# The order of the buffers in SBUF: `small` behind `PB`, then `spare`, the constants and the parameters

## The chip, the cores and the metric

The kernel runs on one core of one Trainium2 chip. The metric is the device time of one execution in microseconds (us). The kernel before has a median of 3994.82 us over three runs (3994.07 to 3999.71). A measurement of this kernel tells a difference of about 0.2%, some 8 us.

## The reference

Two blocks run one after the other on 512 latent tokens of width 1024; the first block also carries 256 context tokens. All values are float32.

```python
def first_block(x, c, ctx, ...):                 # two layers
    for l in range(2):
        h  = modulate(rmsnorm(x), ...);  hc = modulate(rmsnorm(cx), ...)
        mix, mix_c = token_mixers(h, hc, w_in[l], ...)   # neighbourhood attention, gated scan, conv
        x = x + gate * (mix @ w_out[l])
        x = x + gate * expert_choice_ffn(modulate(rmsnorm(x)))   # 16 experts, each takes 64 (+32) tokens
        ...                                              # layer 0: the same for cx

def swiglu(h, w_in, w_out):
    g, u = split(h @ w_in, 2)                    # 1024 -> 2 x 2816
    return (silu(g) * u) @ w_out                 # 2816 -> 1024

def second_block(x, c, ...):                     # two layers
    for layer in range(2):
        x = x + 0.5 * g1 * swiglu(modulate(rms_norm(x)), ffn_w_in[layer, 0], ffn_w_out[layer, 0])
        x = x + g2 * attention(modulate(rms_norm(x)))    # layer 0 differential, layer 1 forgetting
        x = x + 0.5 * g3 * swiglu(modulate(rms_norm(x)), ffn_w_in[layer, 1], ffn_w_out[layer, 1])
    return rms_norm(x, final_g)
```

## The kernel before

Activations lie transposed: 128 features on the partitions, tokens along the row. All weights come from HBM as 800 tiles of 128 x 1024 float32 (512 KB), in the order of their use, into `ring`, a buffer of eight slots. SyncE's queue loads tile g into slot g mod 8 as soon as tile g - 8 is used.

A float32 product is made of three passes of TensorE on values of type float32r. Each weight tile is split: ScalarE writes its rounded part `high` with a cast (`split_high`, L800), VectorE writes the rest `low` in place into the ring slot (`split_low`, L804). The activations are split in the same way beforehand, into two parts x = 0 and x = 1. For each of the eight blocks k of a tile TensorE multiplies `high` with both activation parts, 16 matmuls that the document calls the high pass; then `low` with part 0 alone, 8 matmuls, the low pass (`passes`). Each matmul loads its 128 x 128 weights again. In the profile a matmul stands as `psum<-moving,weights`: `psum<-H_r,small_r` has the activations in `H` moving and weights in `small`. Names that end in `_r` are the same buffers seen as float32r.

Where the high part goes:

- `project` (first two tiles L776 and L784 of `first_pair`, the others L847), `residual` (L1001) of the second layer and of block two: the two halves of `small` in turn, one tile each.
- `project_rows` (L934), where the weights move and the activations are loaded as weights: the same halves of `small`.
- `swiglu`, the four feed-forward stages (up L2279, down L2292): in turn the first half of `small` and 1024 columns of `PB` that begin at a multiple of 128 bytes (`swiglu_weights`). In each stage tile after tile alternates: an even tile has `high` in `small`, an odd one in `PB`; the low pass always reads the tile's ring slot.
- `experts` (L2047, L2066): weight tiles move from `PB`, `H` and the ring; the gathered tokens, loaded as weights, lie in `small` (rounded part) and `H` or `PB` (rest), 96 columns in layer 0, 64 in layer 1.

Products on latent tokens alone have matmuls of 512 columns. In layer 0, and for part of layer 1, latent and context tokens go together: a matmul of 512 columns and one of 256 in turn. The text calls these passes wide.

SBUF is laid out by a chain of allocations, each rounded up to 32 bytes. `X` begins at byte 16512 of each partition, 129 times 128. `X`, `H`, `ring` and `PB` have 24576, 32768, 32768 and 94208 bytes, all multiples of 128, so each of them begins at a multiple of 128. Behind `PB` stand `par` (3376 bytes), `con` (5132), `modc` (720), `modn` (576), `coef` (256), `spare` (8192), `lbc` (96), `tiny` (128), `small` (8192) and `picks` (192).

Of the kernel before, what the change touches and what calls it, by code (L numbers as in the profile page):

```python
# [52 lines left out]

SLOTS = 8
TILE = KT * P
LAMBDA_INIT = 0.2


# [14 lines left out]
def param_columns():  # L73

    at, col = {}, 0
    for name, n in [
        ("norm1", 16), ("norm2", 16), ("b_mod", 96), ("qn", 2), ("kn", 2),
        ("lb", 12), ("hgn", 2), ("conv", 12), ("ada_b", 144), ("norm_g", 48), ("kv_b", 16), ("kv_g", 8),
        ("final_g", 8), ("subln", 1), ("fgate_b", 1), ("rel", 8), ("lam", 4), ("router", 256), ("fgate_w", 128), ("fgate_pad", 48), ("cond", 16),
    ]:  # L80
        at[name] = col
        col += n
    return at, col


PCOL, N_PARAM = param_columns()


def const_columns():
    at, col = {}, 0  # L90
    for name, n in [("ident", P), ("ones", P), ("blk", P), ("iota", NLAT), ("ctx0", 1),
                    ("causal", P), ("masks", 2 * P), ("eps", 1), ("eps12", 1)]:
        at[name] = col
        col += n
    return at, col


CCOL, N_CONST = const_columns()
# [109 lines left out]
def build(nc, wtile, wmod, wshift, conds, params, consts, rope, onehot, biases, x_in, out, dbg=None, dbg_name="X", upto=99, limit=10 ** 9):  # L208
    with ExitStack() as ctx:
        def sb(name, n):  # L210
            return ctx.enter_context(nc.sbuf_tensor(name, [P, n], F32))

        at_byte = {}
        def sb_split(name, n):
            at_byte[name] = (-(-nc.sbuf_base // 32) * 32, n)
            return sb(name, n)

        X = sb_split("X", KT * NTOK)
        H = sb_split("H", 8192)
        ring = sb_split("ring", SLOTS * TILE)  # L220
        PB = sb_split("PB", 23552)
        par = sb("par", N_PARAM)
        con = sb("con", N_CONST)
        modc = sb("modc", 2 * 72 + 36)
        modn = sb("modn", 2 * 72)
        mods, cur = (modc, modn), [0]
        coef = sb("coef", 64)
        spare = sb("spare", 2048)
        lbc = sb("lbc", 24)
        tiny = sb("tiny", 32)  # L230
        small = sb_split("small", 2048)
        picks = sb("picks", 48)
        rb = spare[:, 0:NTOK]

# [17 lines left out]
        inputs_in = sig("inputs_in")  # L252
# [32 lines left out]
        params_in = sig("params_in")  # L285
# [43 lines left out]
        COND = [quarters(PB[:, N_PT * NTOK + i * D:N_PT * NTOK + (i + 1) * D]) for i in range(3)]  # L329
        MOD_WIN = [quarters(T[:, a:a + TILE]) for T, a in ((H, 6144), (H, 7168), (PB, 21504), (PB, 22528))]  # L330
        COND_FFN = Xv[:, 0:4, NLAT:NTOK]
        MOD_FFN = [quarters(spare[:, 0:TILE]), quarters(spare[:, TILE:2 * TILE]), Xv[:, 4:8, NLAT:NTOK]]

        def slot(g):
            return ring[:, (g % SLOTS) * TILE:(g % SLOTS + 1) * TILE]

# [33 lines left out]

        first_tiles = lambda i: PB[:, 2048 + 2 * i * TILE:2048 + 2 * (i + 1) * TILE].rearrange("p (t n) -> p t n", t=2)
        SCALE_W = [first_tiles(i) for i in range(4)]
        SHIFT_W = [first_tiles(4 + i) for i in range(4)]

        @block.sync
        def _(sp):
            def scales(i):
                sp.dma_start(SCALE_W[i], wmod[N_SHIFT + 2 * i:N_SHIFT + 2 * i + 2].rearrange("t p n -> p t n")).then_inc(scale_in[i].sem, 16)

            def shifts(i):  # L380
                sp.dma_start(SHIFT_W[i], wshift[2 * i:2 * i + 2].rearrange("t p n -> p t n")).then_inc(shift_in[i].sem, 16)

            def rows(i):
                sp.dma_start(X[:, 2 * i * NTOK:2 * (i + 1) * NTOK], x_in[:, 2 * i * NTOK:2 * (i + 1) * NTOK]).then_inc(x_in_part[i].sem, 16)
            sp.dma_start(PB[:, N_PT * NTOK:N_PT * NTOK + 2 * D], conds[:, 0:2 * D].broadcast_to([P, 2 * D])).then_inc(cond_loaded.sem, 16)
            sp.dma_start(par[:, :], params).then_inc(params_in.sem, 16)
            scales(0)
            shifts(0)
            sp.dma_start(con[:, :], consts).then_inc(inputs_in.sem, 16)
            scales(1)  # L390
            shifts(1)
            rows(0)
            scales(2)
            shifts(2)
            rows(1)
            scales(3)
            shifts(3)
            rows(2)
            rows(3)
            for g in range(SLOTS):  # L400
                sp.dma_start(slot(g), wtile[g]).then_inc(loaded[g], 16)

            def refill(i, count):
                for j in range(count):
                    g = j + i * SLOTS
                    sp.wait_ge(tile_used, g - SLOTS + 1)
                    src = wtile[g] if isinstance(g, int) else wtile[bass.ds(g, 1)].rearrange("o p n -> (o p) n")
                    sp.dma_start(slot(j), src).then_inc(loaded[j], 16)
            with sp.Fori(1, n_stream // SLOTS) as i:
                refill(i, SLOTS)  # L410
            refill(n_stream // SLOTS, n_stream % SLOTS)
# [116 lines left out]
        class LoadedSquares:  # L528
# [55 lines left out]
            def loads(self, eng):  # L584
                eng.wait_ge(rel_ready.sem, 1)
                A(eng, nc.scalar.activation(LAM[1], bank[5][:, 0:2], ACT.Exp))
                A(eng, nc.scalar.activation(LAM[2][:, 0:1], LAM[1][:, 0:1], ACT.Copy, bias=-LAMBDA_INIT, scale=-1.0))
                nc.scalar.activation(LAMBDA, LAM[1][:, 1:2], ACT.Identity, bias=LAM[2][:, 0:1])
# [29 lines left out]
        class Squares:  # L618
# [4 lines left out]
            def __init__(self, updated, with_ctx, buffers, banks=(6, 7), last=(1, 1), by_part=False, freed=None, moved=None, taken=0):  # L623
                self.taken = taken
                self.updated, self.buffers, self.banks, self.freed, self.moved = updated, buffers, banks, freed, moved
                self.parts = token_parts(with_ctx)
                self.direct = [KT - last[w] for _, _, w in self.parts]
                order = [(k, w) for w in range(len(self.parts)) for k in range(KT)] if by_part else [(k, w) for k in range(KT) for w in range(len(self.parts))]
                self.order, self.place = order, {x: i for i, x in enumerate(order)}
                self.adds = [(k, w) for k, w in order if 1 <= k < self.direct[w]]  # L630
                self.added = {x: i for i, x in enumerate(self.adds)}
                self.b_ready, self.b_added, self.b_sum = square_ready.reserve(len(order)), square_added.reserve(len(self.adds)), squares_summed.reserve(1)
                self.total = [spare[:, 1280 + a:1280 + b] for a, b, w in self.parts]
# [13 lines left out]
            def early(self, eng, k):  # L647
                for _, _, w in self.parts:
                    self.one(eng, k, w)
# [136 lines left out]

        def weight_parts(g0, n, high=lambda j: small_R[:, (j % 2) * TILE:(j % 2 + 1) * TILE], ahead=2, settled=None):

            low = lambda g: ring_R[:, (g % SLOTS) * TILE:(g % SLOTS + 1) * TILE]
            hi0, lo0 = high_ready.reserve(n), low_ready.reserve(n)

            def split_high(eng, j):
                filled(eng, g0 + j)
                if j >= ahead:
                    eng.wait_ge(tile_used, g0 + j - ahead + 1)
                elif settled is not None:
                    eng.wait_ge(tile_used, settled)
                nc.scalar.copy(high(j), slot(g0 + j)).then_inc(high_ready.sem, 1)  # L800

            def split_low(eng, j):
                eng.wait_ge(high_ready.sem, hi0 + j + 1)
                nc.vector.tensor_tensor(low(g0 + j), slot(g0 + j), high(j).bitcast(F32), ALU.subtract).then_inc(low_ready.sem, 1)  # L804

            def passes(eng, j):

                eng.wait_ge(high_ready.sem, hi0 + j + 1)
                yield high(j), (0, 1)
                eng.wait_ge(low_ready.sem, lo0 + j + 1)  # L810
                yield low(g0 + j), (0,)

            def halves(eng, j):
                eng.wait_ge(high_ready.sem, hi0 + j + 1)
                eng.wait_ge(low_ready.sem, lo0 + j + 1)
                return high(j), low(g0 + j)
            return split_high, split_low, passes, halves
# [1668 lines left out]
        def differential(weights, normed, taken):  # L2486
# [51 lines left out]
            def bounds(eng, g):  # L2538
                eng.wait_ge(out_squared.sem, b_sq + 2 * g + 2)
                nc.vector.tensor_scalar(col(1, g), col(0, g), 2.0 ** 116, (1.0 - LAMBDA_INIT) * 2.0 ** -6, ALU.is_lt, ALU.mult)  # L2540
                nc.vector.tensor_scalar(col(2, g), col(0, g), BIG, None, ALU.min)
# [338 lines left out]
```

## Time and profile before

| | |
|---|---|
| three runs, median | 3994.82 us |
| profiled execution | 4002.6 us, of it the span of the trace 4000.8 us |
| TensorE matmul busy | 3690.5 us (92%) |
| VectorE, ScalarE, GpSimd busy | 2344.1, 1753.6, 316.1 us |
| chain that ended last | PE 84%, DVE 7%, ACT 5% |
| granted TensorE clock, mean | 0.936 |

The chain that ended last is followed back from the last instruction, at each step to what released it. Busy time of matmuls overlaps: a matmul's record lasts longer than the time until the next one starts. The pace is therefore read from starts: the start of one group of matmuls to the start of the next, divided by the matmuls between.

### The profile page before, as it was taken

The page shows a single profiled execution, that of the slowest core. Times are in us where ns is not written, and L with a number is a line of the kernel's source. Part 1 is how long each engine was busy: PE and PEld are TensorE (multiplying, and loading weights), DVE is VectorE, ACT ScalarE, POOL GpSimd, SP SyncE. Part 2 cuts the span into 40 slices and gives each one's busy share as a digit, 9 for nine tenths or more (in the row PEclk, how much of TensorE's full clock was granted, in tenths as well). Part 3 has the DMA queues.
Part 4 walks back from the last instruction along what each step waited for, and adds up shares of the span by engine and source line. Part 5 has one row for each costly group of instructions (what it writes and reads, how often), then busy time and mean ns, then how long its engine had stood idle before and what let it go on. Part 6 is the DMA issues. An engine that isn't in the chain of part 4 may idle for free.

```text
span 4000.8 us, 51814 instructions
## 1 busy us (share of the span) xinstructions
PE 3690.5 (92%) x19440; PEld 2851.3 (71%) x19440; DVE 2344.1 (59%) x3576; ACT 1753.6 (44%) x2843; POOL 316.1 (8%) x411
## 2 busy tenths in 40 slices
PE   8997997998999597998999997999999999889998
PEld 7885575666788364556887775787877878657877
DVE  7865836886874857886774327566233332564332
ACT  3336635887333745885222328322223222453222
POOL 0110010110211000000220000111000000000001
PEclk9998597999999577999999998999999999999999
DMA  7562024996654025994874320476223223302222
GB/s 274 176 182 66 2 74 161 362 355 225 222 193 127 1 72 186 363 365 170 290 269 150 101 95 6 149 233 229 95 84 127 96 94 104 139 27 90 95 95 74
DMA packets 167006, 622.25 MB, mean 156 GB/s; under 512 B 19660, under 2 KB 21237, under 8 KB 165629
## 3 DMA queue, kind: packets, MB, share of 16 engines
q1 hardware_dynamic: 118384, 433.15, 30.7%
q0 software_dynamic: 44160, 158.10, 12.3%
q10 hardware_dynamic: 4238, 27.90, 1.8%
q8 instruction: 154, 2.52, 0.3%
q14 instruction: 70, 0.57, 0.1%
HBM read 598.30 MB, written 17.88 MB: 154 GB/s over the span
## 4 chain that ended last, share of the span: by engine, by line
PE 84%; DVE 7%; ACT 5%; issue 2%; DMA 2%; SPq 0%; ACTq 0%; POOL 0%; DVEq 0%; POOLq 0%; PEldq 0%
PE psum L2279 23%; PE psum L2292 12%; PE psum L847 12%; PE psum L2047 8%; PE psum L934 5%; PE psum L2066 4%; PE psum L1001 4%; PE psum L776 3%; PE psum L784 1%; PE psum L1242 1%; PE psum L1232 1%; PE psum L2003 1%; PE psum L1519 1%; PE psum L1529 1%; DVE ring_r L804 1%
## 5 line engine op out<-in xcount | busy, mean ns | idle before, releaser
L800 ACT CAST small_r<-ring 128x1024 fp32r<-128x1024 f32 x264 | 276.6, 1050 | 1071.6 <-PE psum L847 335.4
L804 DVE TENSOR_TENSOR ring_r<-ring,small_r 128x1024 fp32r<-128x1024 f32 x264 | 322.8, 1225 | 682.9 <-ACT small_r L800 682.7
L800 ACT CAST PB_r<-ring 128x1024 fp32r<-128x1024 f32 x344 | 358.0, 1052 | 568.2 <-PE psum L2279 326.5
L804 DVE TENSOR_TENSOR ring_r<-ring,PB_r 128x1024 fp32r<-128x1024 f32 x344 | 414.4, 1222 | 272.5 <-ACT PB_r L800 271.0
L2279 PE MATMUL psum<-H_r,ring_r 128*128 128x512 f32 x1344 | 335.2, 391 | 0.0
L2279 PE MATMUL psum<-H_r,small_r 128*128 128x512 f32 x1344 | 327.7, 396 | 0.0
L2279 PE MATMUL psum<-H_r,PB_r 128*128 128x512 f32 x1344 | 318.3, 389 | 0.0
L2279 PEld LDWEIGHTS psum<-H_r,small_r 128*128 128x128 f32 x1344 | 253.0, 188 | 60.8
L2279 PEld LDWEIGHTS psum<-H_r,ring_r 128*128 128x128 f32 x1344 | 252.2, 188 | 55.2
L2279 PEld LDWEIGHTS psum<-H_r,PB_r 128*128 128x128 f32 x1344 | 252.3, 188 | 53.2
L847 PE MATMUL psum<-H_r,small_r 128*128 128x512 f32 (+1 forms) x1040 | 275.1, 368 | 0.1
L804 DVE TENSOR_TENSOR ring_r<-ring,H_r 128x1024 fp32r<-128x1024 f32 x192 | 231.5, 1222 | 19.6 <-ACT H_r L800 17.1
L800 ACT CAST H_r<-ring 128x1024 fp32r<-128x1024 f32 x192 | 201.1, 1055 | 56.6 <-DMA ring<-wtile 29.2
L847 PEld LDWEIGHTS psum<-H_r,small_r 128*128 128x128 f32 x1040 | 177.3, 188 | 36.3 <-issue 1.8
L2292 PE MATMUL psum<-PB_r,small_r 128*128 128x512 f32 x704 | 178.9, 407 | 14.5 <-DVE PB_r L2325 14.5
L2292 PE MATMUL psum<-PB_r,ring_r 128*128 128x512 f32 x704 | 176.5, 391 | 0.0
L847 PE MATMUL psum<-H_r,ring_r 128*128 128x512 f32 x832 | 172.9, 357 | 0.0
L2292 PEld LDWEIGHTS psum<-PB_r,small_r 128*128 128x128 f32 x704 | 136.7, 195 | 49.2 <-DVE PB_r L2325 16.2
L847 PE MATMUL psum<-X_r,small_r 128*128 128x512 f32 x624 | 170.1, 343 | 0.0
L2292 PE MATMUL psum<-PB_r 128*128 128x512 f32 x704 | 167.4, 389 | 0.0
L2047 PE MATMUL psum<-ring_r,small_r 128*96 128x512 f32 (+1 forms) x512 | 165.7, 405 | 0.5
L2318 DVE TENSOR_TENSOR small<-small,psum 128x512 f32<-128x512 f32 x88 | 60.5, 688 | 174.7 <-PE psum L2279 173.2
(425 smaller groups left out, 6799.4 us busy)
## 6 DMA issues: line engine op xcount, KB each, us to landing
ring<-wtile SPq DMA_DIRECT2D x800, 512.0 KB, 4.9
spare<-wmod POOLq DMA_DIRECT2D x97, 512.0 KB, 4.9
H<-wmod POOLq DMA_DIRECT2D x48, 512.0 KB, 4.6
PB<-wmod POOLq DMA_DIRECT2D x48, 512.0 KB, 4.3
X<-wmod POOLq DMA_DIRECT2D x47, 512.0 KB, 4.9
h_rows<-PB POOLq DMA_DIRECT2D x10, 512.0 KB, 3.5
PB<-wmod SPq DMA_DIRECT2D x4, 1024.0 KB, 15.3
PB<-wshift SPq DMA_DIRECT2D x4, 1024.0 KB, 17.4
```

What stands on the lines that cost most here:

```text
L776: nc.tensor.matmul(out(j, w)[:, 0:e - a], halves[j][z][:, k * P:(k + 1) * P], src[1][0](k, a, e), start=(x == 0 and z == 0), stop=False)
L784: mm = nc.tensor.matmul(out(j, w)[:, 0:e - a], halves[j][0][:, k * P:(k + 1) * P], src[1][1](k, a, e), start=False, stop=(x == KT - 1))
L800: nc.scalar.copy(high(j), slot(g0 + j)).then_inc(high_ready.sem, 1)
L804: nc.vector.tensor_tensor(low(g0 + j), slot(g0 + j), high(j).bitcast(F32), ALU.subtract).then_inc(low_ready.sem, 1)
L847: mm = nc.tensor.matmul(bank[b + w][:, 0:e - a], w_part[:, k * P:(k + 1) * P], src[1][x](k, a, e), start=(not last and k == 0 and x == 0), ...
L934: mm = nc.tensor.matmul(bank[ob(c, t)][:, 0:width], src[1][x](2 * q + k, t * P, (t + 1) * P), w_part[:, 512 * k:512 * k + width], start=(j ...
L1001: mm = nc.tensor.matmul(bank[2 * (j % 2) + w][:, 0:e - a], w_part[:, k * P:(k + 1) * P], parts_at[1][x](k, a, e), start=(not last and k == ...
L2047: mm = nc.tensor.matmul(bank[2 + s][0:M, :], XG[x][:, 2 * q + k, 0:M], w_part[:, 512 * k:512 * k + 512], start=(not low and q == 0 and k = ...
L2066: mm = nc.tensor.matmul(bank[6 + s][0:M, :], HIDT[x][:, f, 0:M], w_part[:, 512 * s:512 * s + 512], start=(not low and f == 0 and x == 0), ...
L2279: mm = nc.tensor.matmul(bank[2 * (p % 2) + z][:, :], w_part[:, k * P:(k + 1) * P], SLIM[1][x](k, 0, NLAT), start=(not last and k == 0 and ...
L2292: mm = nc.tensor.matmul(bank[4 + j % 2][:, :], w_part[:, k * P:(k + 1) * P], HID2[x][:, kk * NLAT:(kk + 1) * NLAT], start=(not last and kk ...
L2318: nc.vector.tensor_tensor(SGF[p % 2], SGF[p % 2], bank[2 * (p % 2) + 1][:, :], ALU.mult).then_inc(prod_ready.sem, 1)
```

## The change

The buffers behind `PB` are allocated in another order, and `con` and `par` are rounded up to a multiple of 32 columns (128 bytes). The two loads of the parameters and constants name their columns. Nothing else differs: the instructions on each of the five engines are the same and stand in the same order, with the same waits; the lines below the new constant have a number that is higher by one. Before, the 18528 bytes between the end of `PB` and `small` (144 x 128 + 96) put `small` at byte 219360, 96 past a multiple of 128; `con` stood 64 past one, `modc` 96, `modn` 64, `tiny` 96, and `par`, `coef`, `spare` and `lbc` at one. Now `small` begins at byte 200832, `spare` at 209024, `con` at 217216, `par` at 222464, `modc` at 225920, `tiny` at 227584, all multiples of 128; `modn` stands 96 past one, `coef` and `lbc` 32.

```diff
+LINE = 32
...
         PB = sb_split("PB", 23552)
-        par = sb("par", N_PARAM)
-        con = sb("con", N_CONST)
+        small = sb_split("small", 2048)
+        spare = sb("spare", 2048)
+        con = sb("con", LINE * -(-N_CONST // LINE))
+        par = sb("par", LINE * -(-N_PARAM // LINE))
         modc = sb("modc", 2 * 72 + 36)
         modn = sb("modn", 2 * 72)
         mods, cur = (modc, modn), [0]
         coef = sb("coef", 64)
-        spare = sb("spare", 2048)
         lbc = sb("lbc", 24)
         tiny = sb("tiny", 32)
-        small = sb_split("small", 2048)
         picks = sb("picks", 48)
...
-            sp.dma_start(par[:, :], params).then_inc(params_in.sem, 16)
+            sp.dma_start(par[:, 0:N_PARAM], params).then_inc(params_in.sem, 16)
...
-            sp.dma_start(con[:, :], consts).then_inc(inputs_in.sem, 16)
+            sp.dma_start(con[:, 0:N_CONST], consts).then_inc(inputs_in.sem, 16)
```

## Rows read from the trace of the kernel before

**Rows 1.** The page: the chain that ended last, share of the span by engine and line.

```profile
PE 84%; DVE 7%; ACT 5%; issue 2%; DMA 2%; SPq 0%; ACTq 0%; POOL 0%; DVEq 0%; POOLq 0%; PEldq 0%
PE psum L2279 23%; PE psum L2292 12%; PE psum L847 12%; PE psum L2047 8%; PE psum L934 5%; PE psum L2066 4%; PE psum L1001 4%; PE psum L776 3%; PE psum L784 1%; PE psum L1242 1%; PE psum L1232 1%; PE psum L2003 1%; PE psum L1519 1%; PE psum L1529 1%; DVE ring_r L804 1%
```

**Rows 2.** The chain in order of time: start us, us, what.

```profile
1899.58 231.70 PE psum L2279 x1008
```

**Rows 3.** Timeline of PE in the up product: start us, us, engine, line, what.

```profile
2697.44 3.90 PE L2279 MATMUL psum<-H_r,small_r 128*128 128x512 f32 x16
2701.18 2.01 PE L2279 MATMUL psum<-H_r,ring_r 128*128 128x512 f32 x8
2703.03 3.79 PE L2279 MATMUL psum<-H_r,PB_r 128*128 128x512 f32 x16
2706.66 1.98 PE L2279 MATMUL psum<-H_r,ring_r 128*128 128x512 f32 x8
2708.47 0.86 PE L2279 MATMUL psum<-H_r,small_r 128*128 128x512 f32 x3
```

**Rows 4.** Groups by line and shape: count, then busy us, mean ns, idle before.

```profile
L2279 PE MATMUL psum<-H_r,small_r 128*128 128x512 f32 x1344 | 327.7, 396 | 0.0
...
L847 PE MATMUL psum<-H_r,small_r 128*128 128x512 f32 x768 | 243.1, 399 | 0.1
L2292 PE MATMUL psum<-PB_r,small_r 128*128 128x512 f32 x704 | 178.9, 407 | 14.5 <-DVE PB_r L2325 14.5
...
L847 PE MATMUL psum<-X_r,small_r 128*128 128x512 f32 x352 | 138.2, 393 | 0.0
...
L847 PE MATMUL psum<-H_r,small_r 128*128 128x256 f32 x272 | 76.1, 280 | 0.0
...
L934 PE MATMUL psum<-small_r,H_r 128*128 128x512 f32 x256 | 62.5, 396 | 1.7 <-ACT PB L865 1.7
...
L1001 PE MATMUL psum<-PB_r,small_r 128*128 128x512 f32 x96 | 23.5, 397 | 1.2 <-DVE X L1037 1.2
```

**Rows 5.** Timeline of PE in the down product.

```profile
2150.93 1.53 PE L2292 MATMUL psum<-PB_r,ring_r 128*128 128x512 f32 x6
2152.30 3.79 PE L2292 MATMUL psum<-PB_r 128*128 128x512 f32 x16
```

**Rows 6.** Timeline of PE in a projection of latent tokens, two tiles (48 matmuls).

```profile
2304.99 3.90 PE L847 MATMUL psum<-H_r,small_r 128*128 128x512 f32 x16
...
2316.16 1.10 PE L847 MATMUL psum<-H_r,small_r 128*128 128x512 f32 x4
```

**Rows 7.** Timeline of PE where `small` moves, one tile (24 matmuls).

```profile
2373.97 3.89 PE L934 MATMUL psum<-small_r,H_r 128*128 128x512 f32 x16
...
2379.56 1.81 PE L934 MATMUL psum<-small_r,H_r 128*128 128x512 f32 x7
```

**Rows 8.** Windows over the experts of layer 1: busy, PEclk, DMA share, GB/s.

```profile
1584.20:1728.40 144.20, 144.20 (x673) 83.35 (x674) 129.98 (x136) 119.62 (x145) 9.83 (x8) 1.00 1.01 365
```

**Rows 9.** Timeline of PE in one expert; 15 matmuls between the two starts.

```profile
1602.41 0.40 PE L2047 MATMUL psum<-PB_r,H_r 128*64 128x512 f32 x1
...
1605.89 0.40 PE L2047 MATMUL psum<-ring_r,small_r 128*64 128x512 f32 x1
```

**Rows 10.** Timeline of PE in a wide high pass of the output projection.

```profile
562.26 5.83 PE L1001 MATMUL psum<-PB_r 128*128 128x512 f32 x32
567.93 2.98 PE L1001 MATMUL psum<-PB_r,ring_r 128*128 128x512 f32 x16
```

**Rows 11.** Timeline of PE in a wide high pass of a projection; eight pairs between the starts.

```profile
155.15 0.51 PE L847 MATMUL psum<-X_r,small_r 128*128 128x512 f32 x2
...
157.92 0.51 PE L847 MATMUL psum<-X_r,small_r 128*128 128x512 f32 x2
```

**Rows 12.** Groups of the cast by line: the same cast into `PB` and `small`.

```profile
L800 ACT CAST PB_r<-ring 128x1024 fp32r<-128x1024 f32 x344 | 358.0, 1052 | 568.2 <-PE psum L2279 326.5 <-PE psum L2292 170.5 <-PE psum L1001 23.2
...
L800 ACT CAST small_r<-ring 128x1024 fp32r<-128x1024 f32 x264 | 276.6, 1050 | 1071.6 <-PE psum L847 335.4 <-PE psum L2279 322.2 <-PE psum L2292 198.2
```

## The prediction

> **What bounds the kernel now.** I read the page's chain of work first: 84% of the span hangs on TensorE, and the lines that lead it are the products of weight tiles: L2279 and L2292 (the four feed-forward stages), L847, L2047, L934, L2066, L1001 [rows 1]. The same chain in order of time shows that such a stage is one unbroken piece of TensorE: 231.70 us for the 1008 matmuls of one up product, and three more pieces like it [rows 2]. Nothing else ends last there, so a nanosecond less per matmul is a nanosecond less in the time, as long as the next tile is there. What matters is therefore the pace, from start to start, and which operand has which pace.
>
> The feed-forward stage is a natural experiment, because its tiles alternate between a high part in `small` and one in `PB`, with the same moving operand, shape and surroundings. The reader is to see four differences of starts in the timeline [rows 3]: the high pass on `small` takes 2701.18 - 2697.44 = 3.74 us, 234 ns a matmul; the low pass on the ring behind it 1.85 us, 231; the high pass on `PB` 3.63 us, 227; the low pass on the ring behind that 1.81 us, 226. So the pass on `small` is slow by 7 ns a matmul, and the pass behind it, whose weights lie in the ring, is still slow by 5. `small` is the one weight buffer that does not begin at a multiple of 128 bytes; `PB`, the ring, `H` and `X` all do, and the diff puts `small` among them. The cast that writes `small` shows nothing of the kind: 1050 ns against 1052 into `PB` [rows 12]. The effect is TensorE's alone, and it looks like two reads, of the weights for the next matmul and of the moving operand, that get into each other's way when one is shifted, and need some matmuls to fall back into step.
>
> **The change part by part.** The instructions, their order and their waits stay. Only places change, so the sum has one kind of term: matmuls that now run at the pace of the `PB` tiles. The measure is one pair of tiles, 48 matmuls. With `small` in one of them it takes 2708.47 - 2697.44 = 11.03 us; two tiles at the pace of the `PB` one would take 2 x (3.63 + 1.81) = 10.88 us. One tile on `small` is therefore worth 0.15 us.
>
> - Up products, L2279: 1344 matmuls on `small` [rows 4], 84 tiles of 16: 84 x 0.15 = 12.6 us.
> - Down products, L2292: 704 matmuls on `small` [rows 4] at 7 ns are 4.9 us. The ring passes behind them are half of 704; a short one of six takes 1.37 us, 228 ns [rows 5], so they lose 2 to 5 ns, together about 1.1 us. Sum 6.0 us.
> - Projections, L847: of the 768 matmuls with `H` moving, 272 are wide ones, since as many of 256 columns stand beside them; of the 352 with `X` moving also 272 (the row of 256 columns with `X` has the same count). That leaves 496 + 80 = 576 on latent tokens alone, 36 tiles [rows 4]. Two such tiles, both on `small`, take 2316.16 - 2304.99 = 11.17 us [rows 6] against 10.88: 18 x 0.29 = 5.2 us.
> - Rows as output, L934: here `small` moves. A tile takes 5.59 us [rows 7] against 5.44; 256 matmuls [rows 4] are 16 tiles: 2.4 us. The passes of 384 columns on the same line have no row at a fast pace; I leave them at nothing, between nothing and the same 0.15 for each of their 24 tiles, 3.6 us.
> - Output projections, L1001: 96 matmuls [rows 4] in each of two places, 12 tiles: 1.8 us. First pairs, L776 and L784: about as many matmuls again, partly behind waits; I take 1.1 us.
>
> These add up to 29.1 us. Two terms are uncertain.
>
> Experts: matmuls on `small` and `H` alternate here at (1605.89 - 1602.41) / 15 = 232 ns [rows 9], 5 ns over the `PB` pace, in 16 x 2 experts of 72 matmuls: at most 2304 x 5 ns = 11.5 us. But in this stage the DMA engines are full, share 1.01 at 365 GB/s [rows 8], and TensorE would only wait sooner for its next tile. The bounds are 0 and 11.5; I take 2, near the row of the full DMA.
>
> Wide passes, L847: `small` costs nothing there now. Eight pairs of 512 and 256 columns take 157.92 - 155.15 = 2.77 us, 346 ns a pair [rows 11]. The wide high pass of the output projection, whose weights lie in `PB` at a multiple of 128, takes 567.93 - 562.26 = 5.67 us for 16 pairs, 354 [rows 10]. So a pass with every operand in line can be caught in a slow step as well. If the 544 wide pairs on `small` [rows 4] went over to 354 ns, that would cost 544 x 8 ns = 4.4 us; a gain is excluded, since 346 is the faster of the two paces. I take half, 2.
>
> `con`, `par`, `modc` and the other small buffers are read by short matmuls, as scalars of a partition, or at the start; VectorE and ScalarE show no dependence on the place in the one pair of rows that tests it [rows 12]. I cost them at nothing, within 1 us either way. `spare` begins at a multiple of 128 before and after.
>
> The sum is 29.1 + 2 - 2 = 29 us. The profiled execution took 4002.6 us, 1.8 over its span; it would take 3973.6. The median of the runs is 7.8 us lower than that execution, and 29 us of it is the same share, so the median goes from 3994.8 to about 3966 us, 0.73% less.
>
> **The rivals.**
>
> *The place does nothing.* The slowness may belong to the order of the passes and not to the address: rings in line are slow behind `small` too [rows 3], and the output projection is slow with nothing out of line [rows 10]. Against it: the same alternation stands in all 84 tiles of L2279, and the moving `small` of L934 is slow as well [rows 7], so what they share is the buffer. Time: 3995 us, within 4.
>
> The Trainium skill would have it so: "SBUF — State Buffer", Operand start alignment, asks only that an operand start at a multiple of its element size, and the section Who interferes with whom gives TensorE two read ports of its own and says "PE and ACT never wait on anyone". By that rule all paces in rows 3 would be equal; the trace disagrees by 7 ns a matmul, without showing that the address is why. By it the sum would be nothing and the time 3995 us.
>
> *Half of it.* The slow step is entered at the start of a pass and left late, as behind `small` now. If tiles on the new `small` still begin in it, only the high passes gain, and the wide ones lose their 4.4: (29.1 / 2) - 4.4 = 10 us, up to 15 without that loss. Time: 3980 to 3985 us.
>
> *Slower.* A wide pass in line that is caught stays caught: all its pairs in that projection run at 354 [rows 10]. If the passes on latent tokens can be caught in the same way once nothing breaks the rhythm, then those that are fast today get slow: 84 tiles on `PB` in the up products (24 matmuls each) and as much as 44 in the down products, together 128 x 24 = 3072 matmuls at 5 ns, 15.4 us, and 4.4 from the wide ones, with no gain on `small`. It decides from the point where more than two thirds of the gain of 29.1 is missing. For it speaks rows 10 alone; against it that every `PB` tile, behind a slow low pass, starts at once at 227. Time: 4014 us.
>
> **How the numbers follow.** Chances: the forecast 0.68, half 0.13, nothing 0.12, slower 0.07. The largest gain by the bounds is 29.1 + 11.5 + 3.6 = 44 us, 3951; the smallest that the range takes in is the case of half, 10 us, 3985. With 2 us of scatter at either end the range is 3949 to 3987; it leaves out the cases of nothing and slower, 0.19. A measurement tells 0.2%, 8 us, from no change. Faster by more than that: forecast and most of half, 0.80; the same: 0.13; slower: 0.07.
>
> **What would show it.** In the profile after: the high pass on `small` in L2279 takes 3.63 us and not 3.74, the low pass behind it 1.81 and not 1.85; an up product is a piece of 228.5 us and not 231.7; two tiles of L847 take 10.9 us; an expert of layer 1 still has its 18 us, or little less; the wide pairs of L847 stand at 346 or 354. The prediction is wrong if the pass on `small` keeps 234 ns, or if a pass that had 227 loses it.

## The result, and the profile after

The changed kernel takes 3976.24 us (median of 5 runs, 3973.15 to 3980.81), the kernel before beside it 3994.82 us (5 runs, 3986.84 to 4000.97). The ratio is 0.9952, 95% interval 0.9937 to 0.9967: a gain of 0.48%, 19 us. The forecast was 3966 us, a gain of 0.73%. So the sign held and the time lies in the range, but the predicted gain is outside the interval: some 10 us of it did not arrive. The profiled execution after has 3976.2 us, with a span of 3974.4.

All lines have moved by one: L2280, L2293, L848, L935, L1002 are L2279, L2292, L847, L934, L1001 of before. The page of the kernel after, first TensorE's share and the chain:

```profile
PE 3659.9 (92%) x19440; PEld 2851.5 (72%) x19440; DVE 2342.6 (59%) x3576; ACT 1749.9 (44%) x2843; POOL 314.5 (8%) x411
...
PE 83%; DVE 7%; ACT 5%; DMA 2%; issue 2%; SPq 0%; ACTq 0%; POOL 0%; DVEq 0%; POOLq 0%; PEldq 0%
...
L2280 PE MATMUL psum<-H_r,small_r 128*128 128x512 f32 x1344 | 318.3, 389 | 0.0
L2280 PE MATMUL psum<-H_r,PB_r 128*128 128x512 f32 x1344 | 318.3, 389 | 0.0
```

The chain still hangs on TensorE, and the matmuls on `small` and on `PB` now have the same mean, 389 ns, where `small` stood at 396 [rows 4]. The chain of the kernel after in order of time (start us, us, what) has the four up products and, among the rest, the down products, the projection on latent tokens and the rows as output:

```profile
1898.78 228.49 PE psum L2280 x1008
2131.46 122.40 PE psum L2293 x528
2272.24 76.39 PE psum L848 x336
2350.30 43.83 PE psum L935 x192
2554.90 228.49 PE psum L2280 x1008
2787.58 121.59 PE psum L2293 x528
...
3033.11 228.49 PE psum L2280 x1008
...
3608.77 228.49 PE psum L2280 x1008
```

Each up product is 3.21 us shorter than the 231.70 of [rows 2]; the forecast's mark was 228.5. Inside one, the timeline of the kernel after:

```profile
2674.42 3.79 PE L2280 MATMUL psum<-H_r,small_r 128*128 128x512 f32 x16
2678.05 1.98 PE L2280 MATMUL psum<-H_r,ring_r 128*128 128x512 f32 x8
2679.86 3.79 PE L2280 MATMUL psum<-H_r,PB_r 128*128 128x512 f32 x16
2683.49 1.98 PE L2280 MATMUL psum<-H_r,ring_r 128*128 128x512 f32 x8
2685.30 3.79 PE L2280 MATMUL psum<-H_r,small_r 128*128 128x512 f32 x16
```

The differences of starts are 3.63, 1.81, 3.63 and 1.81 us: the pass on `small` runs like that on `PB`, and so does the low pass behind it. In [rows 3] they were 3.74, 1.85, 3.63, 1.81. Where `small` moves (L935) the picture is the same, 5.44 us for a tile where [rows 7] had 5.59:

```profile
2372.19 3.79 PE L935 MATMUL psum<-small_r,H_r 128*128 128x512 f32 x16
2375.81 1.98 PE L935 MATMUL psum<-ring_r,H_r 128*128 128x512 f32 x8
2377.63 3.79 PE L935 MATMUL psum<-small_r,H_r 128*128 128x512 f32 x16
```

Two tiles of L848 on latent tokens take 2315.81 - 2304.93 = 10.88 us, as the forecast had them, against 11.17 [rows 6]:

```profile
2304.93 3.79 PE L848 MATMUL psum<-H_r,small_r 128*128 128x512 f32 x16
...
2315.81 3.79 PE L848 MATMUL psum<-H_r,small_r 128*128 128x512 f32 x16
```

### The profile page after: what moved, and what is told of

It reads as the page before. It is cut to its first block, busy times and chain, and to the rows that moved or that the text cites. A ratio compares the mean times of both kernels' runs of the same rounds, so it can differ in the third digit from the quotient of the medians.

```text
span 3974.4 us, 51814 instructions
## 1 busy us (share of the span) xinstructions
PE 3659.9 (92%) x19440; PEld 2851.5 (72%) x19440; DVE 2342.6 (59%) x3576; ACT 1749.9 (44%) x2843; POOL 314.5 (8%) x411
## 3 DMA queue, kind: packets, MB, share of 16 engines
HBM read 598.30 MB, written 17.88 MB: 155 GB/s over the span
## 4 chain that ended last, share of the span: by engine, by line
PE 83%; DVE 7%; ACT 5%; DMA 2%; issue 2%; SPq 0%; ACTq 0%; POOL 0%; DVEq 0%; POOLq 0%; PEldq 0%
PE psum L2280 23%; PE psum L2293 12%; PE psum L848 12%; PE psum L2048 8%; PE psum L935 5%; PE psum L1002 4%; PE psum L2067 4%; PE psum L777 3%; DMA ring<-wtile 1%; PE psum L785 1%; PE psum L1243 1%; PE psum L2004 1%; PE psum L1233 1%; PE psum L1520 1%; PE psum L1530 1%
## 5 line engine op out<-in xcount | busy, mean ns | idle before, releaser
L2280 PE MATMUL psum<-H_r,ring_r 128*128 128x512 f32 x1344 | 332.0, 389 | 0.0
L2280 PE MATMUL psum<-H_r,small_r 128*128 128x512 f32 x1344 | 318.3, 389 | 0.0
L2280 PE MATMUL psum<-H_r,PB_r 128*128 128x512 f32 x1344 | 318.3, 389 | 0.0
L2280 PEld LDWEIGHTS psum<-H_r,ring_r 128*128 128x128 f32 x1344 | 252.4, 188 | 52.3
L2280 PEld LDWEIGHTS psum<-H_r,PB_r 128*128 128x128 f32 x1344 | 252.4, 188 | 52.2
L2280 PEld LDWEIGHTS psum<-H_r,small_r 128*128 128x128 f32 x1344 | 252.4, 188 | 52.2
L848 PE MATMUL psum<-H_r,small_r 128*128 128x512 f32 (+1 forms) x1040 | 273.2, 366 | 0.1
L848 PEld LDWEIGHTS psum<-H_r,small_r 128*128 128x128 f32 x1040 | 177.4, 188 | 34.3 <-issue 1.8
L2293 PE MATMUL psum<-PB_r,small_r 128*128 128x512 f32 x704 | 173.3, 399 | 14.5 <-DVE PB_r L2326 14.5
L2293 PE MATMUL psum<-PB_r,ring_r 128*128 128x512 f32 x704 | 175.3, 390 | 0.0
L848 PE MATMUL psum<-H_r,ring_r 128*128 128x512 f32 x832 | 172.1, 356 | 0.0
L848 PE MATMUL psum<-X_r,small_r 128*128 128x512 f32 x624 | 171.5, 346 | 0.0
L2293 PEld LDWEIGHTS psum<-PB_r,small_r 128*128 128x128 f32 x704 | 135.8, 193 | 44.8 <-DVE PB_r L2326 16.2
L2293 PE MATMUL psum<-PB_r 128*128 128x512 f32 x704 | 167.4, 389 | 0.0
L2319 DVE TENSOR_TENSOR small<-small,psum 128x512 f32<-128x512 f32 x88 | 60.5, 688 | 174.8 <-PE psum L2280 173.3
```

What stands on the lines that cost most here:

```text
L848: mm = nc.tensor.matmul(bank[b + w][:, 0:e - a], w_part[:, k * P:(k + 1) * P], src[1][x](k, a, e), start=(not last and k == 0 and x == 0), ...
L2280: mm = nc.tensor.matmul(bank[2 * (p % 2) + z][:, :], w_part[:, k * P:(k + 1) * P], SLIM[1][x](k, 0, NLAT), start=(not last and k == 0 and ...
L2293: mm = nc.tensor.matmul(bank[4 + j % 2][:, :], w_part[:, k * P:(k + 1) * P], HID2[x][:, kk * NLAT:(kk + 1) * NLAT], start=(not last and kk ...
L2319: nc.vector.tensor_tensor(SGF[p % 2], SGF[p % 2], bank[2 * (p % 2) + 1][:, :], ALU.mult).then_inc(prod_ready.sem, 1)
```

## The experiments

Three things were in question. Which property of the place matters, since the forecast spoke of multiples of 128 bytes? Does the rest of the change (the nearness to `PB`, the places of `spare`, `con` and `par`) do anything? And where did the missing part of the gain go? A pace below is the mean from one matmul's start to the next's, over all matmuls of that kind at the clock level of 2.4 GHz; a step of more than 300 ns is a wait and is left out. The start of `small` is told by its distance from a place that differs from the starts of `X`, `H`, `ring` and `PB` by a multiple of 256 bytes; these four lie 128 past such a multiple themselves. Before, `small` was 96 off; after, 0.

**The old order, with a pad of 32 bytes ahead of `small`.** This puts `small` at a multiple of 128, which is 128 off.

```diff
         tiny = sb("tiny", 32)
+        gap = sb("gap", 8)
         small = sb_split("small", 2048)
```

> The kernel before with 32 bytes ahead of small: small at a multiple of 128 at the far end, con, par and all else where they were. Step theory (what counts is how far small and the other operand of a matmul are apart within 128 bytes): the high pass on small in the up product 3.63 us, the low pass behind it 1.81, an up product 228.5 us, the whole like the changed kernel, about 3976 us. Place theory (what counts is that small lies right behind PB, or what lies beside it): 3.74, 1.85, 231.7, about 3995 us. If con or par had a share, the time lies between.

Measured: 4005.6 us (12 runs) against 3996.2 (23 runs), ratio 1.0026 (1.0013 to 1.0039). A pass on `small` in the timeline takes 2679.31 - 2675.57 = 3.74 us, and the up product keeps its length:

```profile
2675.57 3.90 PE L2280 MATMUL psum<-H_r,small_r 128*128 128x512 f32 x16
2679.31 2.02 PE L2280 MATMUL psum<-H_r,ring_r 128*128 128x512 f32 x8
```
```profile
1899.71 231.85 PE psum L2280 x1008
```

So a multiple of 128 is not the property. The theory on record fell, and a new one was needed: perhaps a larger step, or the nearness to `PB`. (This kernel is even 9 us slower than the one before. Three of its four down products take 123.9 to 124.3 us, where the kernel before has 123.1 in its chain, and a wide pair on `small` takes 351 ns; the rest is mostly a lower granted clock, for which see the last part of the account of the total.)

**The changed kernel, with `small` 24 columns (96 bytes) further,** and 8 columns behind it so that what follows keeps multiples of 128.

```diff
+        gap = sb("gap", 24)
         small = sb_split("small", 2048)
+        gap_behind = sb("gap_behind", 8)
```

> The changed kernel with small 96 bytes further, so 96 past a multiple of 128 as before, but still behind PB; spare, con and par at multiples of 128. Step theory: 3.74 us for the high pass in the up product, 1.85 for the low pass behind, 231.7 for an up product, the whole about 3995 us. Place theory: 3.63, 1.81, 228.5 and 3976 us.

Measured: 3999.03 us (12 runs), ratio 1.0009 (0.9996 to 1.0023). The paces of before are back: 233.8 ns on `small`, 229.1 on the ring, 226.7 on `PB`, and in the chain of this kernel:

```profile
1892.44 231.70 PE psum L2282 x1008
```

The order behind `PB` is kept here, and `spare`, `con` and `par` stay at multiples of 128, and nothing of the gain is left. Within the interval they are worth nothing, as the forecast costed them.

**The same with 16 columns ahead and 16 behind (64 bytes off).**

> The changed kernel with small 64 past a multiple of 128. Step theory with a step of 128: slow as at 96, up product near 231.7 us. With a step of 64 or less: fast, 228.5 us.

Measured: 4003.88 us in one run; 233.2 ns on `small`, 228.4 on the ring, and

```profile
1898.05 231.29 PE psum L2282 x1008
```

**All operands 32 bytes further,** by a pad ahead of `X`; their distances from each other stay.

```diff
+        gap = sb("gap", 8)
```

> The changed kernel with 32 bytes ahead of X: X, H, ring, PB, small and all behind them are 32 past a multiple of 128, and in step with each other. Step theory, where only the distance between the operands counts: up product 228.5 us, as changed. If each operand must itself begin at a multiple of 128: every pass at 234 ns a matmul, an up product about 236 us, the whole above 4010 us.

Measured: 3983.69 us in one run, all three paces 226.7 ns, and

```profile
1904.46 228.50 PE psum L2281 x1008
```

None of the buffers that these matmuls read begins at a multiple of 64 or 128 any more, and the pace is the fast one. What counts is the distance between the operands, not the address itself.

**The changed kernel, with `small` 64 columns (256 bytes) further,** 64 more behind it.

> The changed kernel with small 256 bytes further: the other buffers begin 128 past a multiple of 512, small 384 past one. Off by 128 was slow in the old order, off by 96 and 64 behind PB. Step theory with a step of 256: fast, an up product 228.5 us. With a step of 512 (the bytes of one weight block in a partition): slow, about 231.7 us.

Measured: 3974.43 us in one run, all paces 226.7 ns, and

```profile
1898.69 228.49 PE psum L2282 x1008
```

Of the distances that were tried, 0 and 256 are fast, and 64, 96 and 128 are slow. That fits a step of 256 bytes; 32 and the distances between 128 and 256 were not tried.

**The old order, with a pad of 104 columns ahead of `small`,** which brings it to byte 219776, in step with the others, at the old end of SBUF and with the old places of `con` and `par`.

```diff
         tiny = sb("tiny", 32)
+        gap = sb("gap", 104)
         small = sb_split("small", 2048)
```

> The kernel before with 416 bytes ahead of small: small at the far end, as far from a multiple of 512 as X, H, ring and PB (128), con and par where they were. Step theory: 228.5 us for an up product, 226.7 ns a matmul with small, about 3976 us. Place theory (only behind PB): 231.7 and 3995 us.

Measured: 3974.53 us (6 runs) against 3998.01 (11 runs), ratio 0.9945 (0.9924 to 0.9965); paces 226.7 ns, and

```profile
1898.03 228.49 PE psum L2280 x1008
```

A single pad does all that the change does. With the run at 96 off this settles what the change is: the remainder of one address.

**The changed kernel again,** for a closer size.

> The changed kernel once more, for the size: the forecast of 29 us stands if it comes out at 3966 to 3970 us against a kernel before at 3995; the first result (18.6 us less) stands at 3975 to 3978. Its up products at 228.5 us each time. Places of time that change from run to run at the same pace of TensorE (scan, experts) are no part of the change.

Measured: 3977.02 us (6 runs), ratio 0.9947 (0.9933 to 0.9962), 21 us with an interval of 15 to 27. The 29 us of the forecast are outside it, as in the first comparison.

**The experts' gathered tokens in step.** Their blocks lie 96 columns (384 bytes) apart in both layers (`ROWS`), though layer 1 fills only 64 of them, so every second one is 128 off. Here the blocks of both layers stand 128 columns apart.

```diff
-            XG = [T.rearrange("p (k m) -> p k m", k=KT) for T in (small_R[:, 384:384 + KT * ROWS], H_R[:, wide_at + 2 * TILE:wide_at + 2 * TILE + KT * ROWS])]
-            HIDT = [T.rearrange("p (f m) -> p f m", f=4) for T in (small_R[:, 1152:1152 + 4 * ROWS], PB_R[:, 23040:23040 + 4 * ROWS])]
+            XG = [T.rearrange("p (k m) -> p k m", k=KT) for T in (small_R[:, 0:KT * P], H_R[:, wide_at + 2 * TILE:wide_at + 2 * TILE + KT * P])]
+            HIDT = [T.rearrange("p (f m) -> p f m", f=4) for T in (small_R[:, 1024:1024 + 4 * P], PB_R[:, 23040:23040 + 4 * P])]
```

> The changed kernel with the blocks of gathered and hidden tokens in the experts 128 columns (512 bytes) apart in place of 96, in small, H and PB, so that each begins in step with the weights that move. Step theory of 512: the 2304 matmuls of the experts go from some 232 ns to 227, 11 us less of TensorE. If the DMA bounds the experts, the two stages still take about 300 and 315 us and the whole 3976; if TensorE does, about 3965 us. If the pace stays at 232, the narrow weights (96 and 64 columns) set it.

Measured: 3976.93 us (6 runs), ratio 0.9938 (0.992 to 0.9957), which can't be told from the changed kernel. The expert paces went from some 228 to 234 ns to some 229 to 232 for most groups, not to 227, and the stage from its first matmul to the next stage's took 319.7 us in layer 0 and 298.8 in layer 1, against 311.8 to 316.8 and 300.1 to 303.3 in the six other profiles in step. In layer 0 no gain stands out. In layer 1 it is small but regular: from the first matmul of an expert to that of the next it takes 17.88 us thirteen times in a row,

```profile
1591.08 0.45 PE L2048 MATMUL psum<-PB_r,small_r 128*64 128x512 f32 x1
...
1608.96 0.45 PE L2048 MATMUL psum<-PB_r,small_r 128*64 128x512 f32 x1
```

where the changed kernel has 18.01 for most:

```profile
1600.84 0.45 PE L2048 MATMUL psum<-PB_r,small_r 128*64 128x512 f32 x1
...
1618.85 0.44 PE L2048 MATMUL psum<-PB_r,small_r 128*64 128x512 f32 x1
```

In the changed kernel the windows view of a layer 1 stretch (busy of PE, PEld, DVE, ACT, POOL, then PEclk, DMA share, GB/s) shows the DMA engines as full as [rows 8], and TensorE busy nearly throughout:

```profile
1583.00:1727.00 144.00, 143.46 (x667) 82.69 (x666) 128.97 (x135) 118.36 (x144) 10.63 (x8) 1.00 1.01 363
```

**Only the wide passes out of step.** The halves of `small` lie 4608 bytes apart, and the wide tiles of a projection put their high part 24 columns further.

```diff
-         small = sb_split("small", 2048)
+         small = sb_split("small", 2304)
...
-             weights = weight_parts(FIRST[f"win_{l}"], N_PT + 8, settled=FIRST[f"win_{l}"] if l else None)
+             n_ctx_free = {PT[i] for i in list(range(CB0, CB0 + 6)) + list(range(Q0, K0)) + list(range(G0, CB0))}
+             high_in = lambda j, l=l: (j % 2) * 1152 + (24 if j < N_PT and (l < DEPTH - 1 or j not in n_ctx_free) else 0)
+             weights = weight_parts(FIRST[f"win_{l}"], N_PT + 8, lambda j: small_R[:, high_in(j):high_in(j) + TILE], settled=FIRST[f"win_{l}"] if l else None)
```

> The changed kernel, but only where a projection of layer 0 or 1 has wide passes (512 and 256 columns in turn) its weights in small lie 24 columns, 96 bytes, further; small gets 256 columns more, and its second half begins 4608 bytes behind the first, so that all other uses keep a start that differs from those of X, H, ring and PB by a multiple of 256 bytes. Theory (a wide pass is quicker out of step, as the kernel before had it): a wide pair on small takes about 347 ns again and not 351, the stretch from the first matmul to the first row product of layer 0 some 250 us and not 252.3, the one-size passes stay at 226.7 ns, an up product at 228.5 us; in the total some 2 us less than the changed kernel, which is under what a comparison can tell, 3972 to 3977 us. Rival (the wide pass's slower pace in the changed kernel has nothing to do with the distance of 96 bytes, but with what runs before it): the pairs stay at 351 ns and the stretch at 252.3 us.

Measured: 3975.52 us (4 runs) against 4000.57 (7 runs), ratio 0.9932 (0.9905 to 0.9959). The timeline of the changed kernel, with eight wide pairs between the two starts:

```profile
156.50 0.51 PE L848 MATMUL psum<-X_r,small_r 128*128 128x512 f32 x2
...
159.32 0.53 PE L848 MATMUL psum<-X_r,small_r 128*128 128x512 f32 x2
```

and of this one:

```profile
155.19 0.52 PE L848 MATMUL psum<-X_r,small_r 128*128 128x512 f32 x2
...
157.97 0.51 PE L848 MATMUL psum<-X_r,small_r 128*128 128x512 f32 x2
```

2.82 us against 2.78, 352 ns a pair against 347, where [rows 11] had 346. From the first matmul of the program to the first row product behind layer 0's projection it takes 252.25 us in the changed kernel and 250.09 here, against 250.06 before. So a wide pass is quicker at 96 off than in step, the change costs 2.2 us there, and this kernel has both paces at their better value. A comparison of totals can't tell 2 us, so that it beats the changed kernel is read from its trace alone.

**The kernel before again,** to see what of the first block repeats.

> The kernel before, profiled once more, to see what of the first block repeats. Theory (the gated scans of the first block differ from one execution to the next by the moment at which the granted clock rises, 131 or 139 us in layer 0 and 112 or 118 in layer 1, whatever the place of small): one of the scans may come out on the other level than in the first profile, 136.5 and 118.2 us, while the second block takes 2101.2 us to within 1. Rival (the scans' times belong to the kernel): 136.5 and 118.2 us again.

Measured: 4004.16 us in one run. The second block took 2099.4 us, where 2101.2 to within 1 was expected and the first profile has 2101.4; the scan of layer 0 136.6 (136.5), that of layer 1 112.1 (118.2). The windows view of PE (busy, PEclk, DMA share, GB/s) late in the scan of layer 1 shows the granted clock above its lower level, 1.2 GHz, before 1440; first the profile of before, then this one:

```profile
1420.00:1440.00 20.00, 18.66 (x189) 0.50 0.41 158
```
```profile
1420.00:1440.00 20.00, 17.61 (x200) 0.57 0.09 20
1440.00:1460.00 20.00, 17.59 (x200) 0.83 0.33 139
```

So the code does not fix the scan's time. The same can be seen between the changed kernel's two profiles, in the scan of layer 0, first its own, then that of its repetition:

```profile
480.00:500.00 20.00, 20.00 (x268) 0.50 0.01 2
500.00:520.00 20.00, 18.07 (x309) 0.96 0.41 159
520.00:540.00 20.00, 18.18 (x97) 0.91 0.00 1
```
```profile
480.00:500.00 20.00, 20.00 (x266) 0.50 0.01 2
500.00:520.00 20.00, 20.00 (x216) 0.50 0.40 159
520.00:540.00 20.00, 19.12 (x140) 0.60 0.00 1
```

In both TensorE was busy for all of 480 to 500 at 0.50, the level of 1.2 GHz. In the one the clock then rose and the scan took 131.3 us; in the other it stayed at 0.50 for 20 us more and the scan took 139.3.

## Why the prediction was right, and where it failed

**The pace, and where it stands: it held.** The paces before and after, in ns, with the forecast's term and what the traces give (matmuls at the 2.4 GHz level times the difference, with the low passes; the ring column takes all low passes of the line, so for the up and down products also those behind `PB`):

| | `small` | ring | forecast | measured |
|---|---|---|---|---|
| up L2280 | 233.8, 226.7 | 229.1, 226.7 | 12.6 us | 12.8 |
| down L2293 | 233.9, 226.9 | 228.6, 226.7 | 6.0 | 6.0 |
| L848, latent tokens | 233.8, 227.1 | 230.2, 226.7 | 5.2 | 4.8 |
| L935, 512 columns | 233.6, 226.8 | 231.4, 226.7 | 2.4 | 2.3 |
| L935, 384 columns (weights in `H`; in `X` 174.8, 173.3) | 180.5, 176.1 | 175.6, 173.3 | 0 (0 to 3.6) | 1.6 |
| L1002, 512 columns | 233.7, 227.1 | 229.2, 226.7 | 1.8 | 1.6 |
| first pairs | 232.5, 228.3 | 231.2, 228.4 | 1.1 | 1.4 |

That is 30.5 us against 29.1; the low pass behind a slow pass recovered with it, as the forecast had it. The 384 columns also gain, and I had left them at nothing. That the effect is TensorE's alone was concluded from ScalarE's cast [rows 12]; the trace of before bears it out. At the fifteenth matmul of the pass on `small` in the up product, ScalarE, VectorE and GpSimd are all idle in 39 of the 84 tiles: it takes 233.3 ns there, and 233.5 in the 45 others.

**The wide passes: the size held, by luck.** A loss of 2 us was taken, half of 4.4; it is 2.2 in the changed kernel (0.9 to 2.9 over the six profiles with all passes in step), and the run with only these passes out of step gives it back. But the 4.4 came from [rows 10], whose pace turned out to differ between kernels with all operands of that pass in step, so they were no price for this. The rule behind the loss is not settled: at 64 and 128 off a wide pair on `small` is slow too, 353 and 351 ns.

**The experts: a wrong reason.** I took 2 us of gain, on the ground that the full DMA would keep the rest. Layer 0's stage takes 312.9, 320.0 and 317.0 us in the three profiles at 96 off and 311.8 to 316.8 in step, the run on the experts left out; that is within its scatter, so nothing can be shown there. In layer 1 the full DMA did not set the time of most experts: TensorE is busy throughout [rows 8], and with all blocks in step an expert takes 17.88 us at a DMA share of 1.02 (1600 to 1720 us). What failed there is the pace that the change was to bring: it left every second block of tokens 128 off, and most experts of layer 1 took 18.03, 18.03 and 17.96 us in the three profiles at 96 off and 17.99 to 18.12 in step. Why these matmuls come to some 229 ns with all blocks in step, and not to 227, is not shown.

**The property of the address: a step that failed.** "`small` is the one weight buffer that does not begin at a multiple of 128 bytes" was true, but 128 was only the largest number that the diff suggested. The pad to a multiple of 128 is as slow as before, and an arrangement in which no operand of these passes stands at a multiple of 64 is fast. The forecast came out by luck: 200832 happens to be 73856 (the ring) plus 496 times 256. The rival "the place does nothing" falls with the runs at 96 off and in the old order, and so does the reading of the Trainium skill that stood behind it: "SBUF — State Buffer", Who interferes with whom, says "PE and ACT never wait on anyone". Taken to cover the places of TensorE's own two operands it does not hold here: a matmul on `small` takes 233.8 ns or 226.7 by nothing but the distance of its two operands. The rivals "half" and "slower" fall with the low passes at 226.7 and the passes on `PB`, which kept their pace.

**The total: the step that cost the 10 us.** The forecast set the gain of the matmuls equal to the gain of the kernel ("it would take 3973.6", "29 us of it is the same share"). The profiles say where this holds. A stage is counted here from its first matmul's start to that of the next, the second block from the first matmul of L2280 to the end:

| us, mean (lowest to highest) | 96 off, 3 profiles | in step, 7 profiles | gain |
|---|---|---|---|
| second block | 2101.2 (2099.4 to 2102.7) | 2074.9 (2074.1 to 2077.6) | 26.2 |
| first block, without its scans | 1636.7 (1632.5 to 1641.9) | 1633.2 (1628.1 to 1636.9) | 3.5 |
| its two scans | 249.2 (244.1 to 254.7) | 254.8 (249.4 to 257.5) | -5.6 |

Of the terms, 27.4 us fall on the second block: all but 1.4 us of L848 (160 of its 576 matmuls) and a third of a microsecond of the first pairs. 26.2 arrived. The second row lies within its scatter. What is left is the scans, which the sum did not mention. They run for the most part at the 1.2 GHz level, and their time depends on the moment at which the granted clock rises. Together the three rows give 24 us. The five comparisons with `small` in step have ratios of 0.9932 to 0.9952, 0.57% or 23 us on average; the first happens to be the smallest gain. The intervals of the two comparisons of the changed kernel leave out the 29 us of the forecast; those of the three variants in step are wider and take it in.

Twelve profiles can't tell whether the scans' loss is chance. Layer 1's scan took 112 us in three of the five profiles with `small` out of step, and 118.1 in all seven in step; layer 0's took 132 to 137 out of step and 131 to 139 in step. Three profiles drawn at random out of the twelve would all fall among these five with a probability of 10 in 220, 4.5%.

The granted clock of all runs tells more. The traces show two levels, 1.0 and 0.5, so the mean clock of a run gives its time at the lower one: twice what is missing to 1, times the span. In one and the same comparison the kernel before has a mean clock of 0.9374 (11 runs), some 500 us at the lower level; the old order with the pad of 104 columns has 0.9342, the changed kernel again 0.9333 and the experts in step 0.9335 (6 runs each), 523 to 530 us. These 23 to 29 us are clear of the scatter (standard errors of 3 and 7 to 8 us). What they cost can be estimated in two ways: layer 0's scan took 8.0 us more with 28 us more at the lower level (139.3 us, all of it there, against 131.3 with 111 there), and over 41 runs of the kernel before, each us more at the lower level goes with 0.37 us more of time. That makes 7 to 11 us, the size of the part that did not arrive.

Being in step is not by itself what lengthens the time at the lower level. The twelve runs with `small` 128 off have a mean clock of 0.9345 against 0.9377 of the kernel before beside them (23 runs), some 26 us more, and by the same two rates 8 to 10 us, most of what that kernel is slower. What sets this time in a kernel stays open: no run here changed the scan's clock by itself.

## What to carry to other kernels

Where passes of the same shape alternate between buffers and differ by a few nanoseconds a matmul, write down the start of every operand and compare the distances between what moves and what is loaded as weights, at several remainders; a pad of one buffer tests it. A gain in pace that stands on an unbroken chain arrives nearly whole (26.2 of 27.4 us here); a stage whose time hangs on the granted clock must be left out of such a sum, or be given its own scatter. And before a number such as 128 becomes a rule, test the next one below and above.

## What had not been expected of the hardware

The pace of a float32r matmul of 512 columns depends on the distance of its two operands in SBUF: 226.7 ns at 0 and 256 bytes, 233.2 at 64, 233.8 at 96, 233.4 at 128, and 226.7 again when all operands move by 32 together. The slow pace is a fixed rhythm: at 64 off the steps in a pass on `small` are 236 and 231 ns in turn, at 96 off they run from 231 to 238 and repeat after seven matmuls, and each place in the rhythm keeps its step to within 1 ns (standard deviation) over the tiles of the up product. The low pass right behind, itself in step, averages 231.4 ns over its eight matmuls at 96 off, and the pass on `PB` behind that runs at 227 from its first matmul. With matmuls of 512 and 256 columns in turn, 96 off is the quicker place: 347 ns a pair on `small` against 349 to 351 in step, 351 at 128 and 353 at 64. And the wide high pass of the output projection, in step in every kernel, took 348 ns a pair in four of the twelve profiles, both of the changed kernel among them, and 354 to 355 in the other eight, both of the kernel before and four kernels in step among them; what decides that was not tried. So [rows 10] were no price for a pass in step. The mechanism inside the chip that makes 256 the step is not shown by any run.
